# The samples' B and C rows reach all partitions by a store to DRAM and a broadcast load, in place of products with the identity

## The chip, the cores and the metric

The kernel runs on one core of a Trainium2 chip, as one launch. The metric is the device time of one launch in microseconds (us). A NeuronCore has five engines that run their own instruction streams and meet at semaphores: TensorE (PE in the profile, with its weight loads as PEld), VectorE (DVE), ScalarE (ACT), GpSimd (POOL) and SyncE (SP). SyncE, ScalarE and GpSimd also issue DMAs; the transfers of all three run on the same 16 DMA engines. In the profile q1 is the DMA queue of SyncE, q10 that of ScalarE and q0 that of GpSimd.

## The reference

One layer of a decoder: adaLN and a norm, one wide input projection, an attention branch and a Mamba-2 branch, their gated merge, and an expert mixer. It is computed for a prompt of 512 tokens and for 8 sequences ("samples") of one token each. The change lies in the Mamba-2 step of the 8 samples. With t = 1 the scan is one step for each sample:

```python
xbc, new_conv = causal_conv(xbc_raw, conv_state, conv_w, conv_b)
xs, bm, cm = jnp.split(xbc, [D_INNER, D_INNER + SSM_GROUPS * D_STATE], axis=-1)
dt = jax.nn.softplus(dt_raw + dt_bias)
a = -jnp.exp(a_log)
...
h_new = jnp.exp(acs[:, -1])[..., None, None] * h + jnp.einsum('bjgn,bjgr,bjgrp->bgrpn', bc, to_end, xc)
y = y_diag + y_off        # one token: C . h_new
y = y + d_skip[:, None] * xs
```

So for each of the 8 samples, each of 2048 inner channels c and each of 128 state entries n: h[c, n] = decay[c] * h[c, n] + dt[c] * x[c] * B[g, n], and y[c] = sum over n of h[c, n] * C[g, n], with g one of 4 groups of 512 channels. B and C of one sample are 4 x 128 numbers each.

## The kernel before

The program is a chain of blocks, each a function with one instruction stream for each engine; all engines meet at the end of a block. The block that matters is `sample_scan`, which in the profiled execution runs from about 211 to 435 us. It stands between `convolution` and `prompt_scan`, and no engine starts the next block before all have ended this one.

Two jobs share the block.

**The projection.** 32 chunks of 128 output columns of the input projection are computed (`CHUNKS`; c counts them from 0 to 31). A chunk's weights (512 KB) pass through four engines. SyncE loads them into one of two buffers (`ProjectionWeights.load`, L376), and for chunk c it waits until VectorE has read chunk c - 2. GpSimd rounds them to the high part (`round`, L386), into one of four buffers, and for chunk c waits until product c - 4 is done. VectorE takes the difference as the low part (`lower`, L346). TensorE then makes the product of 48 matmuls (`product`, L352 to L354). ScalarE drains PSUM to `out` (L1400) and stores it to DRAM (L1402). PSUM has two buffers for this. The weights of chunks 0 and 1 are there when the block begins.

**The samples' step.** VectorE first works out dt and the decays (L1473 to L1496), with `lower` of chunks 2, 3, 4 and 5 put in between. After chunk 6 TensorE spreads rates over the partitions (L1449). Then come 8 sequences b, one for each sample, tied to chunk `at` = 8 + 3b. The channels lie on the partitions, and a state (1 MB) is one of two buffers `st`. For sequence b VectorE does in this order: a copy of the B and C columns of the sample, each broadcast along 128 free elements, to `wide` (L1507); `lower` up to chunk at + 1; the decay of the state (L1510); B times dt x, reading B from PSUM, in 4 instructions (L1514); the add to the state (L1517); `lower` of chunks at + 2 and at + 3; state times C, again from PSUM (L1522); the sum (L1526). TensorE makes the rows of B and C: after product `at` it multiplies `wide`, 8 blocks of 128 x 128, by the identity into `psB` (L1458), so that every partition holds every n. It waits for `wide`, and for the last reader of `psB` (L1522 of b - 1).

GpSimd, which also does the rounding, issues the transfers of the states on its own queue. After it has rounded chunk at - 1 it issues the store of state b - 2 (L1419), waits until that has landed, waits until L1522 of b - 2 is over, issues the load of state b (L1422), and only then goes on to round chunk `at`. At the block's end it issues the last two stores (L1425) and the store of `acs` (L1427), and rounds two chunks for the next block.

The code is written out by hand; nothing is planned by costs. The lines that set this order on GpSimd:

```python
if c + 1 in sequence_at:
    b = sequence_at[c + 1]
    if b >= NB:
        pool.wait_ge(updated, b - NB + 1)
        pool.dma_start(view_out[b - NB], st[:, b % NB]).then_inc(stored[b % NB], 16)
        pool.wait_ge(stored[b % NB], 16 * (b // NB))
        pool.wait_ge(summed, b - NB + 1)
    pool.dma_start(st[:, b % NB], view_in[b]).then_inc(st_in[b % NB], 16)
```

## Time and profile before

| | us |
|---|---|
| times of three runs | 3112.91, 3120.83, 3123.15 |
| median | 3120.83 |
| the profiled execution: its own time | 3083.35 |
| its span in the profile | 3081.6 |
| TensorE busy in the span | 2408.8 |
| VectorE busy in the span | 2060.7 |
| GpSimd busy in the span | 1373.3 |
| the block `sample_scan` | about 211 to 435 |

The span is what the profile covers of the execution; its own time is that of the launch. All durations below come from this one execution, and its time lies 1.2% under the median of the three runs. A row of the timeline reads: start, duration, engine, line, operation, result<-operands, and in brackets how long the engine had been idle and what ended that. A matmul of the projection is counted as one instruction of 128 x 260. A name such as `stp_st` is the tile `st` of `sample_scan`, `inp_w` the weight buffers, `frt_x` the tile `S["x"]`, and `keep_proj` a DRAM tensor.

### The profile page before, as it was taken

How to read it: one execution, taken by the hardware profiler on the slowest of the kernel's cores; microseconds unless marked ns; L12 is line 12 of the kernel's file. 1: busy time of each engine (PE TensorE's matmuls, PEld its weight loads, DVE VectorE, ACT ScalarE, POOL GpSimd, SP SyncE). 2: the span in 40 equal slices, each digit the busy share in tenths (PEclk: the TensorE clock that was granted, in tenths of full speed). 3: DMA queues.
4: the chain of work that ended last, by engine and by line, in shares of the span. 5: the costliest groups of instructions: out<-in, count | busy, mean ns of one | idle time of the engine just before them, and what ended most of it. 6: DMA issues, size and time to landing. Idle time of an engine off the chain costs nothing.

```text
span 3081.6 us, 39960 instructions
## 1 busy us (share of the span) xinstructions
PE 2408.8 (78%) x13145; PEld 1907.6 (62%) x13145; DVE 2060.7 (67%) x4028; ACT 979.6 (32%) x3734; POOL 1373.3 (45%) x1183
## 2 busy tenths in 40 slices
PE   6999989969899868777787878878788877882442
PEld 4999988834466534466676677766677766671220
DVE  4675879845401189975685677758677766787777
ACT  3330122232400022134443444344353434441010
POOL 1122322110000047764565666647566654676665
PEclk9999999989999989978888989889898988895666
DMA  6335765260165489996797788869879787798997
GB/s 191 91 88 168 219 180 134 83 198 14 33 195 186 175 290 400 380 339 255 262 349 287 287 311 288 327 242 343 327 271 340 270 311 265 269 382 311 388 344 288
DMA packets 375277, 776.69 MB, mean 252 GB/s; under 512 B 48625, under 2 KB 181538, under 8 KB 375033
## 3 DMA queue, kind: packets, MB, share of 16 engines
q0 software_dynamic: 155568, 566.17, 50.1%
q1 hardware_dynamic: 198378, 183.33, 19.1%
q10 hardware_dynamic: 21124, 24.63, 2.6%
q8 instruction: 105, 1.72, 0.2%
q14 instruction: 102, 0.84, 0.1%
HBM read 744.85 MB, written 29.37 MB: 251 GB/s over the span
## 4 chain that ended last, share of the span: by engine, by line
PE 31%; another core or an unknown queue 8%; issue 7%; DVE 7%; DMA 7%; ACT 5%; SPq 2%; POOL 1%; ACTq 0%; DVEq 0%; POOLq 0%
PE mix_pair L352 7%; PE mix_pair L354 7%; PE mix_pair L353 6%; DMA mix_u<-in_peer_u,mix_ids 2%; DVE mix_u L2658 2%; DVE mix_acc L2545 2%; ACT mix_pair L2362 2%; PE mix_pair L2127 2%; PE mix_pair L2164 2%; DMA pag_kpe<-in_cache_kpe 1%; DMA all_shared<-in_peer_keys 1%; PE mix_pair L2196 1%; PE mix_pair L2095 1%; PE mix_pair L2151 1%
## 5 line engine op out<-in xcount | busy, mean ns | idle before, releaser
L2056 POOL DMA_INDIRECT mix_v<-in_peer_v,mix_ids x512 | 624.5, 1220 | 429.2 <-PE mix_pair L2164 254.1
L2658 DVE CUSTOM_DVE_ANT_0 mix_u<-mix_u,mix_h 128x1024 f32<-128x1024 f32 x512 | 623.7, 1218 | 172.6 <-DMA mix_u<-in_peer_u,mix_ids 154.0
L2049 POOL DMA_INDIRECT mix_u<-in_peer_u,mix_ids x512 | 578.9, 1131 | 357.5 <-DVE mix_dots L2658 167.3
L2545 DVE SCALAR_TENSOR_TENSOR mix_acc<-mix_v,mix_coef,mix_acc 128x1024 f32<-128x1024 f32 x452 | 579.1, 1281 | 0.0
L352 PE MATMUL mix_pair<-pag_wx_hi,pag_ckvT_hi 128*128 128x384 f32 (+3 forms) x1536 | 559.0, 364 | 16.6 <-issue 16.6
L354 PE MATMUL mix_pair<-pag_wx_hi,pag_ckvT_lo 128*128 128x384 f32 (+3 forms) x1536 | 520.4, 339 | 13.8 <-issue 13.5
L353 PE MATMUL mix_pair<-pag_wx_lo,pag_ckvT_hi 128*128 128x384 f32 (+3 forms) x1536 | 522.4, 340 | 9.9 <-issue 9.6
L2362 ACT ACTIVATE mix_pair<-mix_pair 128x128 f32<-128x128 f32 x1024 | 270.7, 264 | 636.7 <-PE mix_pair L354 314.2
L352 PEld LDWEIGHTS mix_pair<-pag_wx_hi,pag_ckvT_hi 128*128 128x128 f32 x1536 | 315.3, 205 | 29.8 <-issue 23.0
L353 PEld LDWEIGHTS mix_pair<-pag_wx_lo,pag_ckvT_hi 128*128 128x128 f32 x1536 | 314.7, 205 | 23.7 <-issue 18.0
L354 PEld LDWEIGHTS mix_pair<-pag_wx_hi,pag_ckvT_lo 128*128 128x128 f32 x1536 | 313.6, 204 | 15.0 <-issue 14.9
L386 POOL CAST inp_w_hi<-inp_w 128x1024 fp32r<-128x1024 f32 x73 | 108.8, 1490 | 376.7 <-DMA inp_w<-in_w_in 292.9
L2362 ACT ACTIVATION_READ_ACCUMULATOR mix_pair<-mix_pair 128x1 f32 x1024 | 192.5, 188 | 0.0
L2164 PE MATMUL mix_pair<-mix_v,mix_diag 128*128 128x512 f32 x224 | 122.1, 673 | 84.4 <-DMA mix_v<-in_peer_v,mix_ids 52.2
L2031 POOL IOTA mix_count_i<- 128x16 int32 x1 | 0.1, 135 | 381.3 <-POOLq L88 381.3
L352 PE MATMUL stp_ps<-inp_h_hi,inp_w_hi 128*128 128x260 f32 x512 | 148.1, 289 | 14.8 <-DVE inp_w_lo L346 9.1
L2127 PE MATMUL mix_pair<-all_ident,pag_ckv 128*128 128x128 f32 x272 | 51.1, 320 | 128.4 <-ACT pag_ckvT_lo L2351 76.2
L354 PE MATMUL stp_ps<-inp_h_hi,inp_w_lo 128*128 128x260 f32 x512 | 146.3, 286 | 0.0
L353 PE MATMUL stp_ps<-inp_h_lo,inp_w_hi 128*128 128x260 f32 x512 | 146.1, 285 | 0.0
L2346 ACT ACTIVATE pag_ckvT_hi<-mix_pair 128x512 fp32r<-128x512 f32 x128 | 76.2, 595 | 177.5 <-PE mix_pair L2129 73.5
L1679 DVE TENSOR_TENSOR mrg_gate<-mrg_psB,mrg_gate 128x520 f32<-128x520 f32 x8 | 5.6, 700 | 185.2 <-PE mrg_psB L1640 185.2
L2127 PEld LDWEIGHTS mix_pair<-all_ident,pag_ckv 128*128 128x128 f32 x272 | 35.4, 162 | 142.1 <-issue 115.7
(542 smaller groups left out, 4817.2 us busy)
## 6 DMA issues: line engine op xcount, KB each, us to landing
inp_w<-in_w_in SPq DMA_DIRECT2D x72, 512.0 KB, 4.4
pag_ckv<-in_cache_ckv SPq DMA_DIRECT2D x68, 256.0 KB
mrg_w_ada<-in_w_ada SPq DMA_DIRECT2D x8, 2048.0 KB, 10.2
chs_wq<-in_peer_wq SPq DMA_DIRECT2D x11, 1024.0 KB
all_shared<-in_cache_ckv SPq DMA_DIRECT2D x40, 256.0 KB
keep_proj<-stp_out ACTq DMA_DIRECT2D x32, 260.0 KB
ada_w_ada<-in_w_ada SPq DMA_DIRECT2D x4, 2048.0 KB, 9.4
stp_st<-in_state_ssm POOLq DMA_DIRECT2D x8, 1024.0 KB, 7.2
```

What stands on the lines that cost most here:

```text
L352: pe.matmul(out, w_hi, x_hi, start=first, stop=False)
L353: pe.matmul(out, w_hi, x_lo, start=False, stop=False)
L354: return pe.matmul(out, w_lo, x_hi, start=False, stop=last)
L386: pool.tensor_copy(self.hi[:, c % 4], self.w[:, c % 2]).then_inc(self.rounded, 1)
L2049: pool.indirect_dma_start(u[:, x % UR, :], None, u_rows, bass.IndirectOffsetOnAxis(at, 0)).then_inc(u_in[x % UR], 16)
L2056: pool.indirect_dma_start(v[:, y % VR, :], None, v_rows, bass.IndirectOffsetOnAxis(at, 0)).then_inc(v_in[y % VR], 16)
L2127: pe.matmul(psT[:, k * P:(k + 1) * P], page_rows(r)[:, k * P:(k + 1) * P], K["ident"][:, :], start=(k == 0), stop=(k == KL - 1), is_transp ...
L2164: last = pe.matmul(psV[:, c, :], diag[:, d % 2, :], v[:, r, c * 512:(c + 1) * 512], start=(x == first_on_pe[t]), stop=(x == last_on_pe[t]))
L2346: act.activation(ckvT_hi[:, g % 2].rearrange("p k n -> p (k n)"), psT, ACT.Copy).then_inc(copied, 1)
L2362: last = act.activation(psN[j][:, at:at + NOPE], psN[j][:, at:at + NOPE], ACT.Square, accum_out=ss[:, b % 2, t, h:h + 1])
L2545: dve.scalar_tensor_tensor(acc[:, :], v[:, r, :], c, acc[:, :], ALU.mult, ALU.add).then_inc(v_used[r], 1)
L2658: dve.tensor_tensor_reduce(u[:, r, :], u[:, r, :], h2[:, t % 2, :], 1.0, 0.0, ALU.mult, ALU.add, dots[:, t % 2, slot:slot + 1]).then_inc(u ...
```

## The change

The 8 x 4 x 2 rows of B and C are first stored, all at once, to a DRAM tensor (the tensor `gate`, which is not in use at that time). SyncE does this at the start of the block, in 8 DMAs, one for each group of B and of C, before it loads the weights of chunk 2. `S["x"]` has n on the partitions and the samples along the free dimension, and the scratch has n along the row: so each element of 4 bytes goes to an address of its own. GpSimd, right behind the load of state b, issues a load of the 1024 numbers of sample b that gives every partition the same 4 KB. It goes to one of two buffers `bc`. Ahead of the first of these loads GpSimd waits for the 8 stores and for `ready`. VectorE reads B and C from `bc` in SBUF in place of `psB` in PSUM and waits for the load in place of the products. The copy to `wide` (L1507), the products with the identity (L1458) and their waits are gone.

```diff
+        psS = m.ps("psS", [P, KI, NR_])
+        bc = m.sb("bc", [P, NB, 2, G, N])
...
         @block.sync
             sp.dma_start(rates_in[:, 2 * TS:], A["d_skip"].rearrange("l h -> h l")).then_inc(loaded, 16)
+            for q in range(2 * G):
+                sp.dma_start(bc_dram[:, q, :].rearrange("b n -> n b"), S["x"][:, XB + q, TP:T], allow_slow_non_contiguous=True).then_inc(bc_stored, 16)
             W.load(sp, FIRST + 2, LAST_C + 2)
...
         @block.gpsimd
                     pool.dma_start(st[:, b % NB], view_in[b]).then_inc(st_in[b % NB], 16)
+                    if b == 0:
+                        pool.wait_ge(ready, 1)
+                        pool.wait_ge(bc_stored, 16 * 2 * G)
+                    pool.dma_start(bc[:, b % NB].rearrange("p j g n -> p (j g n)"), bc_dram[b].rearrange("q n -> (q n)").unsqueeze(0).to_broadcast([P, 2 * G * N])).then_inc(bc_in[b % NB], 16)
...
         @block.tensor
-                if c in sequence_at:
-                    b = sequence_at[c]
-                    pe.wait_ge(widened, b + 1)
-                    if b:
-                        pe.wait_ge(summed, b)
-                    for j in range(2):
-                        for g in range(G):
-                            last = pe.matmul(psB[:, j, g * P:(g + 1) * P], wide[:, G * j + g, :], K["ident"][:, :], start=True, stop=True)
-                    last.then_inc(bc_made, 1)
...
         @block.vector
-                dve.tensor_copy(wide[:, :, :], S["x"][:, XB:XB + 2 * G, TP + b:TP + b + 1].to_broadcast([P, 2 * G, P])).then_inc(widened, 1)
                 lower_to(at + 2)
...
-                dve.wait_ge(bc_made, b + 1)
+                dve.wait_ge(bc_in[b % NB], 16 * (b // NB + 1))
...
-                    last = dve.tensor_tensor(tmp[:, ks, :], psB[:, 0, g * P:(g + 1) * P].rearrange("p (a n) -> p a n", a=1).to_broadcast([P, 4, N]),
+                    last = dve.tensor_tensor(tmp[:, ks, :], bc[:, b % NB, 0, g:g + 1, :].to_broadcast([P, 4, N]),
...
-                                             psB[:, 1, g * P:(g + 1) * P].rearrange("p (a n) -> p a n", a=1).to_broadcast([P, 4, N]), ALU.mult)
+                                             bc[:, b % NB, 1, g:g + 1, :].to_broadcast([P, 4, N]), ALU.mult)
```

SyncE's queue at the start of the block: the stores to the scratch (`keep_gate`) stand between the small loads and the 32 weight loads.

```order
 L1384 DMA stp_a_log<-in_a_log 32x1
 L1385 DMA stp_rates_in<-in_d_skip 32x1
+L1387 DMA keep_gate<-frt_x 128x8x1 x8
 L376 DMA inp_w<-in_w_in 128x8x128 [waits inp_lowered] x32
 L1344 UNCONDITIONAL_BRANCH
```

What moved: every weight load of the block is now issued behind eight DMAs of 128 x 8 elements each.

GpSimd around the second and third sequence, before: three roundings (`CAST`) stand for the three chunks of a sequence, and the state's store and load follow the first of the next three.

```order
L1422 DMA stp_st<-in_state_ssm 128x16x128
L386 CAST inp_w_hi<-inp_w 128x1024 [waits inp_multiplied,inp_w_in0]
L386 CAST inp_w_hi<-inp_w 128x1024 [waits inp_multiplied,inp_w_in1]
L386 CAST inp_w_hi<-inp_w 128x1024 [waits inp_multiplied,inp_w_in0]
L1419 DMA out_ssm_s<-stp_st 128x16x128 [waits stp_updated]
L1422 DMA stp_st<-in_state_ssm 128x16x128 [waits stp_summed,stp_stored0]
L386 CAST inp_w_hi<-inp_w 128x1024 [waits inp_multiplied,inp_w_in1]
```

The same place on GpSimd in the changed kernel:

```order
L1424 DMA stp_st<-in_state_ssm 128x16x128
L1428 DMA stp_bc<-keep_gate 128x1024
L386 CAST inp_w_hi<-inp_w 128x1024 [waits inp_multiplied,inp_w_in0]
L386 CAST inp_w_hi<-inp_w 128x1024 [waits inp_multiplied,inp_w_in1]
L386 CAST inp_w_hi<-inp_w 128x1024 [waits inp_multiplied,inp_w_in0]
L1421 DMA out_ssm_s<-stp_st 128x16x128 [waits stp_updated]
L1424 DMA stp_st<-in_state_ssm 128x16x128 [waits stp_summed,stp_stored0]
L1428 DMA stp_bc<-keep_gate 128x1024
```

What moved: one more DMA issue stands between the state's load and the next rounding.

## Rows read from the trace of the kernel before

**Rows 1.** the page, busy time: us, share of the span, instructions
```profile
PE 2408.8 (78%) x13145; PEld 1907.6 (62%) x13145; DVE 2060.7 (67%) x4028; ACT 979.6 (32%) x3734; POOL 1373.3 (45%) x1183
```

**Rows 2.** stretches: us, busy PE, PEld, DVE, ACT, POOL, clock, DMA, GB/s
```profile
210.00:214.00 4.00, 2.30 (x10) 2.33 (x11) 0.00 (x0) 1.28 (x1) 0.00 (x0) 0.50 0.17 33
214.00:218.00 4.00, 4.00 (x26) 4.00 (x26) 2.42 (x3) 1.48 (x3) 0.84 (x1) 0.72 0.99 258
340.00:380.00 40.00, 37.50 (x314) 37.14 (x313) 33.73 (x31) 3.62 (x6) 12.63 (x10) 1.00 0.76 220
```

**Rows 3.** groups, 214 to 440 us: busy, mean ns, idle before, releaser
```profile
L1514 DVE TENSOR_TENSOR stp_tmp<-stp_psB,stp_dtx 128x512 f32<-128x512 f32 x32 | 19.9, 684 | 29.9 <-PE stp_psB L1458 29.9
...
L1458 PE MATMUL stp_psB<-all_ident,stp_wide 128*128 128x128 f32 x128 | 15.6, 275 | 0.0
```

**Rows 4.** waits of 205 to 445 us: us in total, times, longest
```profile
POOL stp_st L1422 <- DMA out_ssm_s<-stp_st: 35.7, 6, 6.8
DVE stp_tmp L1514 <- PE stp_psB L1458: 29.9, 8, 9.4
...
PE stp_ps L352 <- DVE inp_w_lo L346: 9.1, 8, 1.6
```

**Rows 5.** timeline of ScalarE: start, us, instruction, idle before, releaser
```profile
225.52 0.60 ACT L1400 ACTIVATE stp_out<-stp_ps 128x520 f32<-128x520 f32 x1 [5.13 <-PE stp_ps L354]
...
349.15 0.60 ACT L1400 ACTIVATE stp_out<-stp_ps 128x520 f32<-128x520 f32 x1 [6.57 <-PE stp_ps L354]
...
354.89 0.60 ACT L1400 ACTIVATE stp_out<-stp_ps 128x520 f32<-128x520 f32 x1 [5.14 <-PE stp_ps L354]
...
362.42 0.60 ACT L1400 ACTIVATE stp_out<-stp_ps 128x520 f32<-128x520 f32 x1 [6.92 <-PE stp_ps L354]
```

**Rows 6.** timeline of VectorE, same columns
```profile
219.90 2.36 DVE L346 TENSOR_TENSOR inp_w_lo<-inp_w,inp_w_hi 128x1024 fp32r<-128x1024 f32 x2
...
275.36 2.48 DVE L1514 TENSOR_TENSOR stp_tmp<-stp_psB,stp_dtx 128x512 f32<-128x512 f32 x4 [9.39 <-PE stp_psB L1458]
...
336.31 2.48 DVE L1514 TENSOR_TENSOR stp_tmp<-stp_psB,stp_dtx 128x512 f32<-128x512 f32 x4 [2.99 <-PE stp_psB L1458]
...
435.05 0.29 DVE L1529 TENSOR_TENSOR frt_x<-stp_dtx,stp_y 128x128 f32<-128x128 f32 x1
```

**Rows 7.** timeline of GpSimd, same columns
```profile
217.16 1.04 POOL L386 CAST inp_w_hi<-inp_w 128x1024 fp32r<-128x1024 f32 x1 [19.27 <-DMA inp_w<-in_w_in]
...
329.00 1.05 POOL L386 CAST inp_w_hi<-inp_w 128x1024 fp32r<-128x1024 f32 x1 [0.92 <-DMA inp_w<-in_w_in]
...
337.37 1.16 POOL L1422 DMA_DIRECT2D stp_st<-in_state_ssm  x1 [6.22 <-DMA out_ssm_s<-stp_st]
338.52 1.05 POOL L386 CAST inp_w_hi<-inp_w 128x1024 fp32r<-128x1024 f32 x1
...
411.06 1.29 POOL L386 CAST inp_w_hi<-inp_w 128x1024 fp32r<-128x1024 f32 x1 [0.67 <-DMA inp_w<-in_w_in]
...
425.11 0.55 POOL L1427 DMA_DIRECT2D keep_acs<-frt_acs  x1
```

**Rows 8.** timeline of SyncE's queue, same columns
```profile
212.97 212.14 SPq L376 DMA_DIRECT2D inp_w<-in_w_in  x32
...
621.25 0.38 SPq L1549 DMA_DIRECT2D frt_g_ssm<-in_g_ssm  x1
```

**Rows 9.** q1, 622.2 to 624.1 us (4-byte loads): packets, MB, share
```profile
q1 hardware_dynamic: 2064, 0.01, 57.1%
```

**Rows 10.** q1, 673.7 to 674.8 us (256-byte stores), same columns
```profile
q1 hardware_dynamic: 544, 0.13, 60.3%
```

**Rows 11.** q1, 100 to 190 us (512-byte weight loads), same columns
```profile
q1 hardware_dynamic: 16640, 7.87, 34.5%
```

**Rows 12.** q0, 300 to 420 us; weight loads there: KB, us to landing
```profile
q0 software_dynamic: 3189, 12.28, 35.8%
...
inp_w<-in_w_in SPq DMA_DIRECT2D x18, 512.0 KB, 5.0
```

More of the change, by code:

```diff
@@ L1333, in _, with sample_scan @@
                 dve.tensor_copy(state_out[:, q % 2, :], bank_of(TT, q)[:, :]).then_inc(out_copied, 1)
-def sample_scan(nc, A, K, S, W, FIRST, h_hi, h_lo, proj, acs_dram, outs):
+def sample_scan(nc, A, K, S, W, FIRST, h_hi, h_lo, proj, acs_dram, bc_dram, outs):
     ORDER = 9
@@ L1363, in sample_scan @@
         y = m.sb("y", [P, KI, TS])
-        psS, psB = m.ps("psS", [P, KI, NR_]), m.ps("psB", [P, 2, 512])
-        wide = m.sb("wide", [P, 2 * G, P])
+        psS = m.ps("psS", [P, KI, NR_])
+        bc = m.sb("bc", [P, NB, 2, G, N])
         x = S["dt_raw"]
         s, s2, p_ = (tmp[0:SH].rearrange("p k n -> p (k n)")[:, j * T:(j + 1) * T] for j in range(3))
-        e = wide[0:SH].rearrange("p g n -> p (g n)")[:, 0:T]
+        e = bc[0:SH].rearrange("p b j g n -> p (b j g n)")[:, 0:T]
         st_in = [m.sem(f"st_in{b}") for b in range(NB)]
         stored = [m.sem(f"stored{b}") for b in range(NB)]
-        set_, spread, widened, bc_made, decayed, updated, summed, dtx_made = (m.sem(n) for n in (
-            "set", "spread", "widened", "bc_made", "decayed", "updated", "summed", "dtx_made"))
+        bc_in, bc_stored = [m.sem(f"bc_in{b}") for b in range(NB)], m.sem("bc_stored")
+        set_, spread, decayed, updated, summed, dtx_made = (m.sem(n) for n in ("set", "spread", "decayed", "updated", "summed", "dtx_made"))
         block = ctx.enter_context(nc.Block())
@@ L2726, in step @@
                     convolution(nc, A, K, S, W, at_conv, h_hi, h_lo, D_["proj"], outs, held)
-                    sample_scan(nc, A, K, S, W, at_step, h_hi, h_lo, D_["proj"], D_["acs"], outs)
+                    sample_scan(nc, A, K, S, W, at_step, h_hi, h_lo, D_["proj"], D_["acs"],
+                                D_["gate"].rearrange("t p n -> (t p n)")[0:TS * 2 * G * N].rearrange("(b q n) -> b q n", b=TS, q=2 * G), outs)
                 prompt_scan(nc, A, K, S, W, at_scan, h_hi, h_lo, D_["proj"], D_["acs"], outs, shared)
```

## The prediction

> **What bounds the kernel now.** First the page: TensorE is busy for 78% of the span [rows 1], but the blocks follow one another, so only the block `sample_scan` (211 to 435 us) counts, and what it saves or loses passes to the end at full size. Then the busy time by stretch: in 340 to 380 us, two sequences of the samples' step, TensorE is busy for 37.5 of 40 us and VectorE for 33.7, and the DMA engines are busy for 0.76 of the time [rows 2]. TensorE bounds, with VectorE close behind. Then the waits: VectorE waits 29.9 us in 8 pieces for the products with the identity, TensorE 9.1 us for low parts of weights, and GpSimd 35.7 us in 6 pieces for state stores to land [rows 3]. Last the timelines. ScalarE's drains show TensorE's pace: 349.15 to 354.89 is one product, 5.74 us; 354.89 to 362.42 is one product with the identity products of a sequence, 7.53 us [rows 4]. GpSimd's roundings at 329.00 and 411.06 are four sequences apart [rows 5]: one sequence takes 82.06 / 4 = 20.5 us, though three products are only 17.2.
>
> **What is removed.** On TensorE the 64 identity products (128 records [rows 6]) cost 7.53 - 5.74 = 1.79 us for each sequence, 8 x 1.79 = 14.3 us on the path. The 9.1 us of stalls arise because VectorE was held at L1514 and came late with its low parts; with it running ahead they can go as well. So TensorE's path can shorten by 14.3 + 9.1 = 23.4 us at most. On VectorE go the waits (9.39 us in the first sequence, about 3.0 in the others [rows 7]) and the copy to `wide`, some 0.7 us each; VectorE is then busy some 17 us for each sequence, about TensorE's 17.2, so it doesn't bind by itself. Reading B and C from SBUF in place of PSUM I take at no change: 684 ns for 512 elements [rows 6] leaves little to win, and the product stays one of two tensors.
>
> **What is late next: GpSimd's loop.** With VectorE no longer held, this chain closes on itself once a sequence, read off the timeline [rows 5]: rounding of chunk at + 2 starts, 329.00; it ends (1.0 us) and the state's store is issued; the next load is issued when that has landed, 337.37, so 8.4 us for both; that issue takes 1.15 us; the next rounding starts at 338.52. New behind it is the issue of the `bc` load. It is bounded by 0.55 us (the store of `acs`, 32 partitions) and 1.16 us (a state's load, 2048 rows of 512 bytes) [rows 5]; I take 1.0, since it has 128 partitions. Then the rounding (1.05), the low part on VectorE (1.2, half of the 2.36 for two [rows 7]) and the next weights' way in: 217.16 - 212.97 = 5.0 us to landing beside the states [rows 8] and 0.2 to the rounding, 5.2 (217.16 - 212.97 = 4.2 us without them [rows 5, 9]). Sum: 8.4 + 1.15 + 1.0 + 1.05 + 1.2 + 5.2 = 18.0 us. The DMA engines carry more in less time: they are busy 0.76 x 20.5 = 15.6 us for each sequence, and a `bc` load adds 128 packets of 4 KB. At a state's packet time, 0.358 x 120 x 16 / 3189 = 0.215 us [rows 8], that is 128 / 16 x 0.215 = 1.7 us, so 17.3 busy out of 18. Stores and loads will land later for it; I put 0.7 us on the cycle and take 18.7 (17.6 to 20.5). The `bc` load itself is hidden: it is issued a whole sequence ahead of its use.
>
> What this loop saves: 9.4 us in the first sequence, 3.0 us of waiting in the last, and 20.5 - 18.7 = 1.8 us in each of 6 between, 10.8: together 23.2 us, what TensorE's path gives too. **Gain inside the sequences: 23 us.** A shorter cycle gives no more, since TensorE caps it; at 20.5 us it is 12.4.
>
> **What is added at the start: the stores to the scratch.** SyncE issues 8 DMAs of 1024 elements, at 0.38 us each like that of `g_ssm` [rows 9], 3 us. They are 8 x 1024 = 8192 elements of 4 bytes. The weights of chunk 2 stand behind them on the same queue [rows 9], so their landing moves back by the time S that the 16 engines need for the 8192. No row shows 4-byte stores to DRAM. The nearest: 4-byte loads to SBUF, 0.571 x 1.9 x 16 / 2064 = 8.4 ns of an engine each [rows 10], so S = 4.3 us; 256-byte stores to DRAM, 0.603 x 1.1 x 16 / 544 = 19.5 ns [rows 11], S = 10.0; 512-byte weight rows, 0.345 x 90 x 16 / 16640 = 29.9 ns [rows 12], S = 15.3; and far off, a state's packet, 215 ns [rows 8], S = 110. I take 19.5 ns, the only store into DRAM of small pieces: **S = 10 us**.
>
> TensorE has products 0 and 1 ahead of it, and begins product 2 at about 225.4 (the drain of product 1 is at 225.52 [rows 4]). The low part of chunk 2 is ready at 219.90 + 1.2 = 221.1 [rows 7]. So 4.3 us of S are covered, and 5.7 are lost. A TensorE that stood for that long comes back at the lower clock: at the block's start the granted clock is 0.50 in 210 to 214 us and 0.72 in 214 to 218 [rows 2], 1.2 GHz for part of them, which costs 2.3 x 0.5 + 4 x 0.28 = 2.3 us. VectorE's chain for dt stands behind the same low parts and moves back by as much; what follows is tied to it and TensorE alike, so nothing is won back. **Loss at the start: 8 us.**
>
> Here the Trainium skill speaks against the change: "DMA: Bandwidth & Descriptors", section "Specifications", says that line rate needs at least 512 bytes and that below it the engine does a read-modify-write. The rows do not show a doubling: half the bytes cost 19.5 ns against 29.9 [rows 11, 12]. But no row shows pieces under 256 bytes going to DRAM, and by the rule each of the 8192 would be a load and a store.
>
> **The sum.** -23 + 8 = -15 us, against the profiled 3083.35. Put on the median of the runs, 3120.8 - 15 = **3106 us**. A difference of 0.3% (9.4 us) is about what a measurement of this kernel can tell from no change.
>
> **The rivals.**
> - *Cheap elements.* The stores go like the 4-byte loads, S = 4.3, just covered: -23 us, 3098. For it: nothing waits for a store's content. Against it: the loads write to SBUF, these to DRAM.
> - *Load and store for each element.* 8.4 + 19.5 = 27.9 ns, S = 14.3, start 12.3: -11 us, 3110. (This is what the page's rule would do here.)
> - *The loop doesn't speed up.* With the DMA engines near full, the state's store and the weights land so much later that a sequence stays at 20.5 us. Gain 12.4, start 8: -4 us, 3117. For it: 17.3 busy of 18 us is 0.96, where these rows show 0.76. Against it: waits of 35.7 us for stores [rows 3] were there at 0.76 with the engines idle a quarter of the time.
> - *Elements collide: slower.* The elements that share a 512-byte row of the scratch come from 128 partitions and all 16 engines. If they are written one after another, a store can take four times the 19.5 ns: 78 ns, S = 40, start 40 - 4.3 + 2.3 = 38, net +15 us, 3136. It turns into a loss from S = 27, that is 53 ns for each element. For it: the price is known for no such store. Against it: both small forms that the rows show stay under 20 ns.
>
> **How the numbers follow.** Forecast 36%; cheap 14%; load and store 12%; the loop 16%; collision 22%. The first two are faster by more than 9.4 us, but for some 4 points of the forecast's own spread; of the third a third is: faster 0.50. The rest of these and the loop give same 0.28; slower 0.22. The range must reach from the cheap case less some 5 us for the spread of the runs (3093) to the collision case (3136), beyond which lies about half of its 22%.
>
> **What would show it.** Right: in the changed profile no L1458; the first weight rounding of the block at about 217.2 + 10 = 227; a gap on TensorE of 5 to 6 us ahead of product 2 and a half clock behind it; one sequence 18 to 19 us; GpSimd's waits for stores still there, VectorE now waiting for roundings in place of `psB`; the block some 15 us shorter, everything behind it as before. Wrong: a first rounding later than 244 (S over 27) makes it a loss; a distance of roundings of 20.5 us makes it nothing; a wait of L1510 of the changed kernel for the `bc` load would mean that the load isn't hidden, which none of the cases has.

## The result, and the profile after

A note on reading: from its third group on, the prediction counts the groups of rows differently from the headings that they stand under:

| the prediction's | 1, 2 | 3 | 4 | 5 | 6 | 7 | 8 | 9 | 10 | 11 | 12 |
|---|---|---|---|---|---|---|---|---|---|---|---|
| heading | Rows 1, 2 | Rows 4 (waits) | Rows 5 (ScalarE) | Rows 7 (GpSimd) | Rows 3 (operations) | Rows 6 (VectorE) | Rows 12 (q0) | Rows 8 (SyncE) | Rows 9 (4-byte loads) | Rows 10 (256-byte stores) | Rows 11 (512-byte loads) |

"217.16 - 212.97 = 5.0" there should read 4.2; the 5.0 us is the landing time of Rows 12. By the prediction's own terms the loss begins at S = 25 (23 + 4.3 - 2.3), not 27. From here on the numbers in brackets are those of the headings.

| | us |
|---|---|
| predicted | 3106 (3093 to 3136) |
| the changed kernel, median of 42 runs | 3133.31 |
| the kernel before, median of 42 runs beside them | 3104.74 |
| ratio | 1.0069, 95% interval 1.0046 to 1.0093 |
| the changed kernel's profiled execution, its own time | 3154.42 |

Forecast was 15 us faster. It is slower, by 14 to 29 us by the interval and by 28.6 us between the medians. The two differ since single runs scatter by 2 to 3% and the ratio leaves the slower ones of both kernels out, the medians don't. The time lies inside the stated range all the same; that is luck, as the section on why the prediction was wrong shows.

Below, `sample_scan` is measured in the profiles from the issue of the store at L996 to that of the loads at L1162: 208.96 to 435.60 = **226.64 us** before, 209.07 to 478.49 = **269.42 us** after, +42.8 us. Where it went shows in four views of the changed kernel. SyncE's queue (start, us, instruction), beside [rows 8]:

```profile
213.08 35.49 SPq L1387 DMA_DIRECT2D keep_gate<-frt_x  x8
248.61 46.56 SPq L376 DMA_DIRECT2D inp_w<-in_w_in  x8
```

The 8 stores hold the queue for 35.5 us, so the weights behind them, issued at 212.97 before, go out at 248.61. GpSimd, same columns with the idle time before and its releaser, beside [rows 7]:

```profile
268.30 1.04 POOL L386 CAST inp_w_hi<-inp_w 128x1024 fp32r<-128x1024 f32 x1 [70.06 <-DMA inp_w<-in_w_in]
...
371.68 1.59 POOL L386 CAST inp_w_hi<-inp_w 128x1024 fp32r<-128x1024 f32 x1 [0.65 <-DMA inp_w<-in_w_in]
373.21 1.17 POOL L1421 DMA_DIRECT2D out_ssm_s<-stp_st  x1
380.48 1.16 POOL L1424 DMA_DIRECT2D stp_st<-in_state_ssm  x1 [6.10 <-DMA out_ssm_s<-stp_st]
381.63 0.56 POOL L1428 DMA_DIRECT2D stp_bc<-keep_gate  x1
382.19 1.05 POOL L386 CAST inp_w_hi<-inp_w 128x1024 fp32r<-128x1024 f32 x1
391.79 1.05 POOL L386 CAST inp_w_hi<-inp_w 128x1024 fp32r<-128x1024 f32 x1 [8.55 <-DMA inp_w<-in_w_in]
393.48 1.59 POOL L386 CAST inp_w_hi<-inp_w 128x1024 fp32r<-128x1024 f32 x1 [0.65 <-DMA inp_w<-in_w_in]
```

The first rounding comes at 268.30, before at 217.16: less the block's own shift of 0.11, the weights are 51.0 us late. That is the prediction's S (how much later the first weights behind the stores come), put there at 10 us. Further down is the sequence loop: the rounding of chunk at + 2 starts at 371.68 and the next sequence's at 393.48, 21.8 us apart (20.5 before, 18.7 forecast).

TensorE's timeline, the one row of product 2's start; then the waits of 205 to 480 us (us in total, times, longest), beside [rows 4]:

```profile
270.81 0.56 PE L352 MATMUL stp_ps<-inp_h_hi,inp_w_hi 128*128 128x260 f32 x1 [43.64 <-DVE inp_w_lo L346]
```

```profile
POOL inp_w_hi L386 <- DMA inp_w<-in_w_in: 168.6, 24, 70.1
DVE inp_w_lo L346 <- POOL inp_w_hi L386: 83.6, 15, 49.5
...
PE stp_ps L352 <- DVE inp_w_lo L346: 54.9, 6, 43.6
POOL stp_st L1424 <- DMA out_ssm_s<-stp_st: 36.7, 6, 7.3
```

TensorE stands for 43.6 us before product 2. VectorE's wait for `psB` is gone, as the change says, but in its place it waits for roundings: 83.6 us, 49.5 of them in one piece, so 34 us in the rest of the block against the 29.9 us that it waited for `psB`. Stretches (us, busy PE, PEld, DVE, ACT, POOL, clock, DMA, GB/s), beside [rows 2]:

```profile
236.00:268.00 32.00, 0.00 (x0) 0.00 (x0) 0.00 (x0) 0.00 (x0) 0.00 (x0) 0.50 0.61 40
...
340.00:380.00 40.00, 38.40 (x320) 38.02 (x318) 30.63 (x27) 5.52 (x8) 9.70 (x9) 1.00 0.82 251
```

For 32 us no engine computes and the granted clock is 0.50 (1.2 GHz), with the DMA engines at 0.61.

VectorE's products with B and C read from SBUF now. The group over the whole block (busy, mean ns), beside L1514 of [rows 3], and two groups of four from VectorE's timeline:

```profile
L1510 DVE TENSOR_TENSOR stp_tmp<-stp_bc,stp_dtx 128x512 f32<-128x512 f32 x32 | 22.3, 757 | 0.3
```

```profile
311.97 3.34 DVE L1510 TENSOR_TENSOR stp_tmp<-stp_bc,stp_dtx 128x512 f32<-128x512 f32 x4
...
332.26 2.50 DVE L1510 TENSOR_TENSOR stp_tmp<-stp_bc,stp_dtx 128x512 f32<-128x512 f32 x4
```

Four of them take 2.49 to 2.50 us where GpSimd rounds nothing beside them, as from PSUM (2.48). The 5 of 16 groups beside which a rounding ran for 0.9 to 1.5 us took 3.2 to 3.3 us, so the mean is 757 ns against 684. In the kernel before, a rounding ran beside these products for at most 0.3 us, and they always took 2.47 to 2.49; whether reads from PSUM would be held up as well, no run shows.

### The profile page after: what moved, and what is told of

Same layout as the page of the kernel before. It is cut to its first block, busy times and chain, and to the rows that moved or that the text cites. A ratio compares the mean times of both kernels' runs of the same rounds, so it can differ in the third digit from the quotient of the medians.

```text
span 3152.7 us, 39714 instructions
## 1 busy us (share of the span) xinstructions
PE 2411.6 (76%) x13017; PEld 1915.0 (61%) x13017; DVE 2057.9 (65%) x4020; ACT 979.8 (31%) x3734; POOL 1378.8 (44%) x1191
## 3 DMA queue, kind: packets, MB, share of 16 engines
q0 software_dynamic: 156720, 570.36, 49.5%
q1 hardware_dynamic: 206698, 183.36, 19.7%
## 4 chain that ended last, share of the span: by engine, by line
PE 28%; issue 9%; another core or an unknown queue 8%; DVE 7%; DMA 6%; ACT 5%; POOL 1%; SPq 0%; ACTq 0%; POOLq 0%; DVEq 0%
PE mix_pair L352 6%; PE mix_pair L354 6%; PE mix_pair L353 6%; DMA mix_u<-in_peer_u,mix_ids 4%; DVE mix_acc L2541 3%; DVE mix_u L2654 2%; ACT mix_pair L2358 2%; PE mix_pair L2123 2%; PE mix_pair L2160 2%; PE mix_pair L2192 1%; PE mix_pair L2091 1%; PE mix_pair L2147 1%; PE mix_pair L2130 1%; PE mix_pair L2062 1%
## 5 line engine op out<-in xcount | busy, mean ns | idle before, releaser
L352 PE MATMUL mix_pair<-pag_wx_hi,pag_ckvT_hi 128*128 128x384 f32 (+3 forms) x1536 | 561.5, 366 | 10.3 <-issue 10.2
L354 PE MATMUL mix_pair<-pag_wx_hi,pag_ckvT_lo 128*128 128x384 f32 (+3 forms) x1536 | 521.6, 340 | 16.5 <-issue 16.3
L353 PE MATMUL mix_pair<-pag_wx_lo,pag_ckvT_hi 128*128 128x384 f32 (+3 forms) x1536 | 523.9, 341 | 12.4 <-issue 12.3
L352 PEld LDWEIGHTS mix_pair<-pag_wx_hi,pag_ckvT_hi 128*128 128x128 f32 x1536 | 316.2, 206 | 26.8 <-issue 19.0
L352 PE MATMUL stp_ps<-inp_h_hi,inp_w_hi 128*128 128x260 f32 x512 | 153.5, 300 | 62.0 <-DVE inp_w_lo L346 54.9
L346 DVE TENSOR_TENSOR inp_w_lo<-inp_w,inp_w_hi 128x1024 fp32r<-128x1024 f32 x73 | 91.1, 1250 | 93.9 <-POOL inp_w_hi L386 93.4
L352 PEld LDWEIGHTS stp_ps<-inp_h_hi,inp_w_hi 128*128 128x128 f32 x512 | 104.3, 204 | 62.2 <-issue 62.2
```

The lines of the kernel that those rows point to most:

```text
L346: dve.tensor_tensor(lo, x, hi.bitcast(F32), ALU.subtract).then_inc(lo_made, 1)
L352: pe.matmul(out, w_hi, x_hi, start=first, stop=False)
L353: pe.matmul(out, w_hi, x_lo, start=False, stop=False)
L354: return pe.matmul(out, w_lo, x_hi, start=False, stop=last)
```

## The experiments

Three theories. **Stores**: the 4-byte stores cost about 100 ns of a DMA engine each and not 19.5, and the weights behind them starve TensorE. **Loop**: GpSimd's loop doesn't get shorter, so the gain inside the sequences stays small. **The broadcast loads** as the culprit is the rival. "Block" is `sample_scan`'s length as above, with its difference from the 226.64 us of before, and S the delay of the first rounding against 217.16, less the block's shift. "ns of an engine each" is S x 16 divided by the number of pieces: a delay shared out over the 16 engines, not a time for which they were seen busy. Ratios are to the kernel before, with 95% intervals; blocks come from one profile of each kernel.

### The stores alone, and the loads alone

Before, plus the 8 stores and a wait that they are done; nothing reads them:

```diff
+            for q in range(2 * G):
+                sp.dma_start(bc_dram[:, q, :].rearrange("b n -> n b"), S["x"][:, XB + q, TP:T], allow_slow_non_contiguous=True).then_inc(bc_stored, 16)
...
+            sp.wait_ge(bc_stored, 16 * 2 * G)
```

> The kernel before with the 8 element stores to the scratch added at the place where the changed kernel has them (and a wait for them at the end of SyncE's stream); nothing reads the scratch, the identity products stay. Theory: the stores' own time, some 50 us at about 100 ns of a DMA engine for each element, stands ahead of the weights of chunk 2 and is nearly the whole loss. Then the first weight rounding of the block comes at about 268 us in place of 217, TensorE stands for about 44 us ahead of product 2, and the block is 42 to 46 us longer than the block of before. Rival: the loss comes from the broadcast loads and the waits they bring, and the stores are drained beside other work; then this kernel's block is at most 10 us longer.

Block 208.85 to 486.13 = 277.28, **+50.6 us**; ratio 1.0156 (1.0080 to 1.0233). First rounding, GpSimd's timeline:

```profile
270.74 1.03 POOL L386 CAST inp_w_hi<-inp_w 128x1024 fp32r<-128x1024 f32 x1 [72.72 <-DMA inp_w<-in_w_in]
```

S = 53.7 us: the stores do it alone. The block lies 5 us above the 42 to 46 expected, since S is 54 and not 50.

After, without the stores; the broadcast loads read a weight's rows, so the samples' B and C are other numbers:

```diff
-            for q in range(2 * G):
-                sp.dma_start(bc_dram[:, q, :].rearrange("b n -> n b"), S["x"][:, XB + q, TP:T], allow_slow_non_contiguous=True).then_inc(bc_stored, 16)
...
-                    pool.dma_start(bc[:, b % NB]..., bc_dram[b]...
+                    pool.dma_start(bc[:, b % NB]..., bc_dram[b % 4]...
```

> The changed kernel without the stores: the broadcast loads read 4 KB rows of an input (b_ada) in place of the scratch, so the samples' B and C are other numbers and the samples' results are not the reference's; all else is as in the changed kernel. Theory of the prediction: without the start's loss the block is 23 us shorter than before, with 18.7 us between the roundings of one sequence and the next. Rival, from the changed kernel's profile (roundings 21.8 us apart in its middle): the weight loads now run beside the state's load and the broadcast load and land later, so a sequence takes 20.5 to 22 us and the block is 5 to 13 us shorter.

Block 209.64 to 429.57 = 219.93, **-6.7 us**, first rounding at 217.74; ratio 1.0014 (0.9970 to 1.0059). The delay at the start is gone, and what the rest of the change brings is 7 us and not 23: the state stores are (413.49 - 305.05) / 5 = 21.7 us apart, by the same count 20.4 before (the five sequences between the second store and the first behind the loop). The second failed term stands here by itself.

### Four times the stores

```diff
+            for r in range(4):
+                if r:
+                    sp.wait_ge(bc_stored, 16 * 2 * G * r)
+                for q in range(2 * G):
...
```

> As the run with the stores alone, but the 8 stores are issued four times, each round waiting for the one before. Theory: the price is one of each element and is no artefact of the profiler, so both in the profile and in the timed runs the kernel is about 4 x 50 = 200 us slower than before, less the 4 us that are covered (190 to 210). Rival: the profiler's own records slow small DMAs down; then the timed runs show much less, near 4 x 25 = 100 us, since the changed kernel's block was 41 us longer in the profile and its timed runs only 21 us slower.

Block 420.88, +194.2; ratio 1.0651 (1.0576 to 1.0725), some 203 us. The two runs without the profiler took 3298 and 3324 us against a median of 3119 before, 179 and 205 us more, so the profiler doesn't make the price. The first rounding at 415.97 gives (415.97 - 270.74) / 3 = 48.4 us for 8192 stores: 48.4 x 16 / 8192 = **94.5 ns** of an engine each.

### What makes a store dear: its neighbours

The same stores as in the first experiment, with the destination spread out, or as runs, or loads of 4 bytes in their place:

```diff
-  bc_dram[:, q, :].rearrange("b n -> n b")          # 4 bytes, adjacent
+  bc_dram[:, q, :, 0:1].rearrange("b n a -> n (b a)")   # a = 2, 4, 8, 16: 8, 16, 32, 64 bytes apart
...
+  bc_dram[q]                                        # [n, b]: 1024 runs of 32 bytes
...
+  sp.dma_start(spare[:, q, :], bc_dram, allow_slow_non_contiguous=True)   # 8192 loads of 4 bytes
```

> The kernel before with the 8 element stores alone, but each element goes to a 64-byte line of its own (16 elements apart) in place of 4 bytes beside the next. Theory of the collision (the prediction's slower rival): elements that share a line are written one after another, so apart they are cheap, as the 4-byte loads: 8 to 20 ns of an engine each, the first weight rounding at 221 to 227 us. Rival: the price is that of any store of 4 bytes to DRAM, some 95 to 105 ns; then the first rounding stays at 265 to 275 us.

> The kernel before with 8 stores of the same 32 KB, laid out as they lie in SBUF: each partition writes its 8 samples as one run of 32 bytes, 1024 runs in place of 8192 elements; nothing reads them. Price of a store by its number: 1024 x 100 ns / 16 = 6.4 us, the first weight rounding at 222 to 224 us. Rival, price by bytes: as with single elements, 268 us.

> The kernel before with 8 DMAs of 1024 elements of 4 bytes in the other direction, from an input to a spare tile, at the same place in SyncE's queue. Theory: loads of 4 bytes cost 8.4 ns of an engine as in the trace of before, so 4 to 5 us for the 8192: first weight rounding at 221 to 223 us, and nothing lost on TensorE. Rival: 1024-element DMAs cost SyncE or the engines as much in either direction; then it is at 260 us or later.

> The kernel before with the element stores alone, elements 32 bytes apart (64 bytes apart cost 15.6 us in all, 4 bytes apart 51 to 54). If two stores collide when they fall in one line of 64 bytes, pairs collide and the price is between, 18 to 30 us; if the line is 32 bytes, it is 15 to 17 us as with 64.

> Before with the 8 stores of 1024 elements alone, the elements 8 bytes apart in the scratch (adjacent: 50.6 us longer in `sample_scan`, some 100 ns an element of one of 16 engines; 32 bytes apart: 27 ns; 64 bytes apart: 30 ns). If elements within a line of 32 bytes or more collide by count (8 to a line adjacent, 4 here, 1 at 32 bytes), the price falls with that count: between 27 and 100 ns, around 60 to 70 ns, S = 30 to 36 us, block 26 to 32 us longer than before's 226.64. If what collides is every write that covers less than some line, whatever the neighbours are, it stays at 100 ns until the spacing reaches that line: S about 50, block 48 to 52 us longer.

> As the one with 8 bytes, now 16 bytes apart. By the count of elements in a line of 32 bytes (2): 35 to 50 ns, S = 18 to 25 us, block 14 to 21 us longer than before's. By the rule that any neighbour within the line is enough: about 100 ns, 48 to 52 us longer. If the line is only 16 bytes, no collision: 27 to 30 ns, 9 to 12 us longer.

| destination | queue held, us | first rounding | S, us | ns of an engine each | block |
|---|---|---|---|---|---|
| adjacent (stores alone) | 34.7 | 270.74 | 53.7 | 104.9 | +50.6 |
| 8 bytes apart | 28.8 | 259.83 | 42.3 | 82.7 | +40.7 |
| 16 bytes apart | 16.5 | 239.13 | 21.2 | 41.3 | +17.1 |
| 32 bytes apart | 7.0 | 231.73 | 13.9 | 27.1 | +9.4 |
| 64 bytes apart | 6.4 | 231.26 | 15.6 | 30.5 | +12.7 |
| 1024 runs of 32 bytes | 3.75 | 220.78 | 3.8 | 60 a run | -1.0 |
| 8192 loads of 4 bytes | 5.1 | 223.48 | 5.4 | 10.5 | +0.1 |

The rows of SyncE behind the first column, of the kernels with 8, 16 and 64 bytes:

```profile
213.30 28.78 SPq L1388 DMA_DIRECT2D keep_x<-frt_x  x8
```

```profile
213.76 16.49 SPq L1388 DMA_DIRECT2D keep_x<-frt_x  x8
```

```profile
211.45 6.38 SPq L1388 DMA_DIRECT2D keep_x<-frt_x  x8
```

The first column is part of S: as long as SyncE is held by the 8 DMAs, the weights wait. For the runs of 32 bytes and for the loads it is nearly all of it (3.75 of 3.8 us, 5.1 of 5.4), so their 60 and 10.5 ns are upper bounds of what the engines need.

The same 8192 elements from the same places cost a little over a quarter once they no longer share 32 bytes. The price falls with the number of elements in 32 bytes (8, 4, 2, 1), so the theory that any neighbour is enough falls: it had 100 ns for 8 and for 16 bytes. At 8 bytes the 82.7 is above the 60 to 70 that a price in proportion gives; at 64 bytes the 30.5 lies under that of any shared spacing, but above the 8 to 20 that had been expected. The spread ones went to another scratch tensor (`x1`); since the price changes in steps within it, the tensor isn't the cause. With the distance the stretch of DRAM that is written grows too, and no run holds that fixed: that it is the shared 32 bytes fits all seven rows, but is an inference from them. Why such writes hold one another up, no run shows; the distance from which they don't is between 16 and 32 bytes, each from one profile (the adjacent case gave S = 48.6, 51.0 and 53.7 in three kernels).

The last two rows also say how steady the block of the kernel before is: with a delay of 4 to 5 us, which TensorE's products ahead cover, it is 225.67 and 226.77 us against 226.64.

By the Trainium skill, "DMA: Bandwidth & Descriptors", section "Specifications", every write below 512 bytes is a read and a write. The stores that stand apart agree in size: 27 to 30 ns, where the prediction put a load and a store at 27.9; that they read first, no run shows. It gives no reason for the step from there to 100. The 32-byte runs are under 512 bytes as well; they are cheap since there are only 1024 of them.

### The stores on GpSimd's queue

After, with the 8 stores issued by GpSimd ahead of its first state load, so that SyncE's weights are not behind them in order:

```diff
+            for q in range(2 * G):
+                pool.dma_start(bc_dram[:, q, :].rearrange("b n -> n b"), S["x"][:, XB + q, TP:T], allow_slow_non_contiguous=True).then_inc(bc_stored, 16)
```

> The changed kernel with its 8 element stores issued by GpSimd at the block's start, ahead of its roundings, in place of SyncE ahead of the weights. Theory A: what costs is that the weights stand behind the stores in one queue; on a queue of their own the stores share the engines packet by packet, the weights of chunk 2 come at 218 to 230 us, and the block is 5 to 12 us shorter than before. Theory B: the engines are held by the stores whatever the queue (the store of product 0 by ScalarE also went slowly in the changed kernel), so the weights still come 30 to 50 us late.

Block 248.59, **+21.9 us**; ratio 1.0068 (0.9944 to 1.0192). GpSimd's timeline:

```profile
213.32 7.38 POOL L1412 DMA_DIRECT2D keep_gate<-frt_x  x8 [14.29 <-POOLq L974]
240.75 1.04 POOL L386 CAST inp_w_hi<-inp_w 128x1024 fp32r<-128x1024 f32 x1 [20.05 <-DMA inp_w<-in_w_in]
258.48 1.04 POOL L386 CAST inp_w_hi<-inp_w 128x1024 fp32r<-128x1024 f32 x1 [16.69 <-DMA inp_w<-in_w_in]
```

Weights on a queue of their own are still 22.4 us late and the next ones wait again, so neither theory holds: of the 51.0 us more than half goes with the order on SyncE's queue, 22.4 us stay without it. That what stays is the DMA engines, which both queues share, is the likely reading, but not shown: GpSimd also issues these stores in its own way (its queue has 198 packets in 213 to 250 us, where SyncE's had over 7000), so their price may be another.

### The rows turned by TensorE

After, but the rows are made by 8 transposes on TensorE, copied out by ScalarE and stored as 8 rows of 4 KB:

```diff
-                sp.dma_start(bc_dram[:, q, :].rearrange("b n -> n b"), ...
...
+                last = pe.transpose(psR[:, q // G, (q % G) * P:(q % G + 1) * P], S["x"][:, XB + q, TP:T], K["ident"][:, :])
...
+            act.activation(rows_bc[:, :, :], psR[:, :, :], ACT.Copy).then_inc(bc_rows, 1)
+            act.wait_ge(bc_rows, 1)
+            act.dma_start(bc_dram.rearrange("b (j g) n -> b j (g n)", j=2), rows_bc[:, :, :]).then_inc(bc_stored, 16)
```

> The changed kernel with another way to the scratch: TensorE turns the samples' B and C into rows (8 transposes of 128 x 8 ahead of product 0), ScalarE copies them from PSUM and issues one store of 8 rows of 4 KB. Theory: if the price lies in the 8192 elements of 4 bytes, this start costs under 2 us, the first weight rounding is back at 217 to 219 us, and the block is as long as without stores, within 3 us. Rival: if it is the wait for DRAM and the turn-around through it that costs, the block stays longer than before.

Block 208.96 to 423.61 = 214.65, **-12.0 us**, first rounding at 217.03; ratio 1.0004 (0.9961 to 1.0047). This is the change with its costly step mended, and it still gives half of the 23 us. What is missing is in GpSimd's loop. One sequence of it there:

```profile
323.05 1.50 POOL L386 CAST inp_w_hi<-inp_w 128x1024 fp32r<-128x1024 f32 x1 [7.54 <-DMA inp_w<-in_w_in]
324.50 1.17 POOL L1424 DMA_DIRECT2D out_ssm_s<-stp_st  x1
331.59 1.16 POOL L1427 DMA_DIRECT2D stp_st<-in_state_ssm  x1 [5.92 <-DMA out_ssm_s<-stp_st]
332.74 0.56 POOL L1431 DMA_DIRECT2D stp_bc<-keep_gate  x1
333.30 1.05 POOL L386 CAST inp_w_hi<-inp_w 128x1024 fp32r<-128x1024 f32 x1
...
344.18 1.37 POOL L386 CAST inp_w_hi<-inp_w 128x1024 fp32r<-128x1024 f32 x1 [5.86 <-DMA inp_w<-in_w_in]
```

The chain is the predicted one, link by link: 323.05 to 331.59 is 8.5 us (8.4 taken), the loads' issue 1.7 (2.15), the rounding 1.05. VectorE's low part runs from 334.38 to 335.6, and the next weights are rounded at 344.18, 8.6 us later, where 5.2 was taken (before, the two low parts of 341.76 end at 344.1 and the next rounding starts at 349.18, 5.1 us). Over all six sequences this way in takes 8.2 us (7.5 to 8.6; 7.8 in a second profile), in the kernel before 5.5 (5.0 to 6.4), and from the rounding to the load's issue 8.4. So the sum of the prediction comes out at 8.4 + 1.7 + 2.3 + 8.2 = 20.6 us, which is what was measured; the 3.0 us on the way in of the weights are what it lacked.

In this version 13 of the 16 groups of four products with B and C have a rounding beside them and take 3.2 to 4.2 us, 51.0 us for all of them against 39.7 before. They are not in the chain above; whether they lengthen it elsewhere wasn't tried.

### Who makes the weights late

Four edits: no `bc` load after sample 1 (samples 2 to 7 then use the rows of samples 0 and 1); GpSimd rounds chunk `at` ahead of its wait for the state's store; the state loads of samples 2 to 7, or the state stores of samples 0 to 5, cut to 16 of each row's 128 numbers.

```diff
+                    if b < NB:
                         pool.dma_start(bc[:, b % NB]...
...
+                if c in sequence_at and sequence_at[c] >= NB:      # after W.round of chunk c
+                    pool.wait_ge(stored[b % NB], 16 * (b // NB))
...
+                        pool.dma_start(st[:, b % NB, :, 0:16], view_in[b][:, :, 0:16])
...
+                        pool.dma_start(view_out[b - NB][:, :, 0:16], st[:, b % NB, :, 0:16])
```

> The kernel with the rows made by TensorE (block 12.0 us shorter than before, stores of states 20.6 us apart), with the broadcast loads left out for samples 2 to 7: these use the rows of samples 0 and 1 again, so the results of 6 samples are not the reference's. Theory A: it is the broadcast load that slows the weights beside it (8.6 us from low part to the rounding of the chunk two on, against 5.2 before); without it that is 6 to 7 us, a sequence takes 18.5 to 19.5 us and the block is 20 to 24 us shorter than before. Theory B: it is the state's load, which TensorE's waits held apart from the weights in the kernel before; then a sequence stays at 20 to 20.6 us and the block is 12 to 15 us shorter.

> The kernel with the rows made by TensorE, and GpSimd rounds chunk at before it waits for the store of state b - 2 and loads state b (it stood behind that wait before). Theory: the loop rounding, store, wait, load, rounding, low part, weights is the bound of a sequence; with the wait taken out of it VectorE's 17 us or TensorE's 17.2 us bound, a sequence takes 17.2 to 18.5 us and the block is 20 to 28 us shorter than before. Rival: the DMA engines bound (0.84 busy in the kernel it is made from, over 20.6 us); then a sequence takes 19.5 us or more and the block is at most 17 us shorter.

> The version with the rows turned by TensorE (its `sample_scan` was 12.0 us shorter than before's, its sequences 20.6 us apart), with the state loads of samples 2 to 7 cut to 16 of each row's 128 numbers (64 bytes in place of 512, the same count of pieces; those samples' states are then partly old numbers). The step in question: the prediction said 18.7 us a sequence, the runs gave 20.2 to 21.8. Theory A: the state's load and the weights of the next chunk run side by side on the 16 DMA engines, and that makes the weights late (8 to 9 us from GpSimd's rounding of one chunk to the rounding of the next, where before had 5.1). Cut short, the weights land after about 5 us again, the roundings are 17.5 to 18.5 us apart, and `sample_scan` is 12 to 17 us shorter than e3's block of 214.65, so 198 to 203 us. Theory B: the total of bytes isn't the matter; the issue of 2048 pieces holds things, and that stays: weights still 8 us, sequences 20 us or more, block 212 to 215.

> The same version as a start, with whole state loads, but the state stores of samples 0 to 5 cut to 16 of each row's 128 numbers (the rest of those outputs isn't written). It asks whether the loop is held by the wait for the store to land, as the prediction's sum has it (8.4 us from a rounding to the load's issue). If the loop is one chain, a store that lands some 3 to 4 us sooner takes that off each of 5 or 6 sequences: 16.5 to 17.5 us of chain, TensorE's own 17.2 us then bounds, and the block is 12 to 18 us shorter than 214.65, 197 to 203 us. If instead the weights' own way in is what sets the pace (its 8 us are there whenever the state's load is), the gain is 0 to 6 us, 209 to 215.

| | state stores apart, us | block | ratio |
|---|---|---|---|
| rows by TensorE | 20.6 | 214.65 | 1.0004 (0.9961 to 1.0047) |
| two `bc` loads only | 20.3 | 214.20 | 0.9970 (0.9927 to 1.0012) |
| rounding first | 21.5 | 225.02 | 0.9995 (0.9962 to 1.0027) |
| short state loads | 19.1 | 206.00 | 0.9878 (0.9802 to 0.9953) |
| short state stores | 19.7 | 211.09 | none |

The `bc` loads are not it (block 0.4 us shorter), though without them the DMA engines' share in 300 to 400 us falls from 0.84 to 0.76, that of before. So a fuller DMA by itself doesn't make the weights late. The state's load does, for the most part: with short ones the way in of the weights takes 6.3 us over six sequences (4.6 to 7.9) and not 8.2, and the block is 8.7 us shorter; 12 to 17 had been expected. So it makes 1.9 of the 2.7 us that 8.2 lies above 5.5; the other 0.8 stay open. (The ratio of this version, 0.9878, is some 37 us, the block only 20.6; that is not explained.)

With short stores the time from the rounding to the load's issue falls by 1.8 us to 6.6, and the way in of the weights is 7.9, but a sequence is only 0.9 us shorter: VectorE, busy elsewhere, now gets later to the low part that frees the buffer, which ends 3.5 us after its rounding starts and not 2.3. GpSimd's timeline of that kernel, and VectorE's:

```profile
326.41 1.16 POOL L1427 DMA_DIRECT2D stp_st<-in_state_ssm  x1 [3.62 <-DMA out_ssm_s<-stp_st]
...
337.84 1.05 POOL L386 CAST inp_w_hi<-inp_w 128x1024 fp32r<-128x1024 f32 x1 [8.27 <-DMA inp_w<-in_w_in]
```

```profile
328.70 3.08 DVE L346 TENSOR_TENSOR inp_w_lo<-inp_w,inp_w_hi 128x1024 fp32r<-128x1024 f32 x2
```

Rounding first made it worse, where 17.2 to 18.5 us a sequence had been expected: GpSimd was free early, then waited 9.15 us for weights that were under way beside the state and the `bc` rows (9.0 us to landing, 6.2 with rows by TensorE). So a wait taken out of the chain came back in the landing times of its transfers.

The same move in the kernel before:

> Control: the kernel before with the same move of GpSimd's rounding alone, identity products and all. TensorE bounds there with 17.2 + 1.8 = 19.0 us for a sequence, and its stalls of 9.1 us are for low parts that are late since VectorE waits for the products; so 1 to 1.4 us of the 20.5 go at most, and the block is 0 to 9 us shorter. If it is shorter by as much as the kernel above, the change has no part in that gain.

Block 222.11, -4.5 us; ratio 1.0052 (1.0003 to 1.0100). TensorE's stalls at L352 fall from 9.1 to 4.7 us and the wait for `psB` falls from 29.9 to 22.1 us; the block's 4.5 us don't show in the time, which came out 0.5% longer, with the interval just clear of 1. What makes it longer lies outside the block and isn't explained; it is a warning against reading a block's few us from ratios.

### From the block to the whole

> The changed kernel once more, with nothing edited. Its profiled `sample_scan` was 42.8 us longer than before's, but over 42 runs of each the ratio was 1.0069 [1.0046, 1.0093], 14 to 29 us. Theory A: the block's length repeats within 3 us (266 to 273 us here) and the whole kernel's medians differ by 25 to 45 us, so the loss of the block reaches the end and the ratio's smaller middle comes from the spread of the runs. Theory B: the block's length varies from run to run by 10 us or more (the weights' landing after the stores moves), and the profiled one was a long one: here 245 to 262 us. Theory C: the block repeats at 269, and the medians differ by 20 us or less: something behind the block gives half of it back, and a second profile should show the stretch behind the block shorter than before's 2646 us.

> The version with the rows turned by TensorE once more, with nothing edited: its `sample_scan` was 12.0 us shorter than before's in the profile, its time 1.0004 [0.9961, 1.0047] of before's over 3 rounds. If the block's gain reaches the end, 5 rounds give a ratio of about 0.996 (12 of 3040 us) and the block is 213 to 217 us again. If it is given back behind the block, the ratio is 1.000 with the block as short as before.

The changed kernel: block 207.49 to 468.45 = 260.96 (+34.3), S = 48.6 us, state stores 20.6 apart; medians 3061.92 against 3032.90, +29.0, ratio 1.0104 (1.0048 to 1.0160). The delay at the start repeats; the sequences' length varies (20.6 and 21.8 us). For the block that is theory B's case, for the medians theory A's: the difference reaches the end. Rows by TensorE: block 216.55 (-10.1), ratio 0.9986 (0.9937 to 1.0035), which doesn't tell the two outcomes apart. The reason is what stands behind the block; stretches of equal place in the kernel, in the changed kernel's two profiles (columns as above), the last 1900 us:

```profile
1243.00:3152.00 1909.00, 1371.14 (x6848) 1113.15 (x6846) 1383.35 (x2741) 696.81 (x3235) 1160.49 (x988) 0.83 0.84 308
```

```profile
1243.00:3031.00 1788.00, 1321.22 (x6822) 1077.10 (x6822) 1371.74 (x2721) 696.38 (x3228) 1149.76 (x980) 0.85 0.88 326
```

The same code takes 1909 and some 1798 us (the second starts 10 us later in it). A gain of 10 us in a block can't be told from nothing beside that. In the profiles it can: the block of rows by TensorE was 214.65 and 216.55 us, that of the kernel before and of the two that hardly alter it 225.67 to 226.77. That the version with rows by TensorE is faster as a whole is not shown.

## Why the prediction was wrong, point by point

- **The price of a store.** The term that failed: "I take 19.5 ns, the only store into DRAM of small pieces". It is 95 to 105 ns, S 48.6 to 53.7 us. The row it came from writes whole pieces of 256 bytes, so it could not show what happens between neighbours. The slower rival had the mechanism, as far as the runs show it (elements that share a line held one another up), and the sign (a first rounding later than 244); its factor of four on 19.5 ns gave 78, and it was five. Its line was 512 bytes; it is between 16 and 32.
- **The loss at the start.** 8 us forecast. The drain of product 2 is at 278.60, before at 231.26: 47.2 us later, less the shift of 0.11. By the prediction's own steps it is 51.0 - 4.3 + 2.3 = 49.0, so the term was right but for S. Most of the missing 1.8: VectorE took up the first low part 1.1 us after the rounding (268.30 to 269.44), before 2.7 us (217.16 to 219.90), and the lower clock cost 2.05 us at most (270.81 to 278.60 for a product of 5.74).
- **The gain inside.** 23 us forecast; 42.8 - 47.2 = -4.4 in the profile of the result, -45.7 + 34.3 = -11.4 in its second profile, -6.7 without the stores, -12.0 with rows by TensorE. The step that failed is "the next weights' way in ... 5.2": it is 8.2 with rows by TensorE, and most of the difference goes when the state's load beside it is short. "The loop doesn't speed up" at 20.5 us and 12.4 us of gain is what came. The 0.7 us put on the cycle for contention should have been 2.6 (20.6 against the sum of 18.0), though the load on the DMA engines was foreseen: 17.3 us busy a sequence, and 0.84 x 20.6 is 17.3.
- **TensorE's side.** The products and their 1.79 us are gone, as forecast. In the version with rows by TensorE its drains are 5.74 us apart for eleven chunks in a row, 272.78 to 330.18; then the loop catches it, and one drain comes 10.6 us after the last (348.60 to 359.18).
- **At no change.** B and C from SBUF: right only where no rounding runs beside the products; with one the four take 3.2 to 4.2 us and not 2.5. The `bc` load hidden: right, no wait for it and no effect when left out. Its issue: 0.56 us, 1.0 taken.
- **Load and store for each element.** 27.9 ns: the size that elements that stand apart have (27 to 30), and the smaller part of the price here.
- **The chances.** 22% stood on the side that came, and the range ended 15 us above the median of before. The medians lie 29 us apart; that 3133 is under 3136 is luck, due to the later median of before (3104.74 in place of 3120.83).

## What to carry to other kernels

A store that scatters 4-byte elements so that neighbours in DRAM come from different partitions cost about 100 ns of a DMA engine for each here; turn the tile on TensorE first, or lay the scratch out so that each partition writes a run (the 32-byte runs cost 3.8 us in place of 50; what the broadcast load would then cost, reading single elements, wasn't run). Whatever stood behind such a scatter on its queue waited for all of it, and another queue helped only by half. A chain that another wait has hidden must be costed with its own transfers side by side: once it bounds, a landing time in it is that beside the chain's other transfers, not that of the row before.

## What the runs showed of the hardware

- 4-byte stores to DRAM: 95 to 105 ns of an engine (S x 16 / 8192) when adjacent, 83, 41 and 27 to 31 at 8, 16 and 32 or more bytes apart; 4-byte loads 10.5 ns at most.
- VectorE's product of two SBUF operands (4 x 128x512 f32): 2.5 us alone, 3.2 to 4.2 us where GpSimd rounds in SBUF beside it for 0.9 to 1.8 us.
- The price is not even over the time. SyncE's queue in the changed kernel (packets, MB, share of 16 engines) in 213 to 222, in 222 to 238 and in 238 to 248 us:

```profile
q1 hardware_dynamic: 2780, 0.01, 42.4%
```

```profile
q1 hardware_dynamic: 1843, 0.01, 99.5%
```

```profile
q1 hardware_dynamic: 2533, 0.01, 17.2%
```

That is 0.424 x 9 x 16 / 2780 = 22 ns a packet at first, then 138 ns, then 11 ns. In the middle stretch q10, with ScalarE's store of 260 KB, stands at 60.1% beside the 99.5%, more than one whole together, so the times of packets overlap there and 138 ns isn't what one packet costs. The first packets look like the 256-byte stores of [rows 10]; the jam comes later. ScalarE's store was issued at 220.65, just ahead of it; whether it has a part in it wasn't tried.
- TensorE's last matmul of product 1 ends at 227.18 in the trace, yet ScalarE drains it only at 233.63, with 13.01 us of idle time whose releaser the trace gives as "remote". The same idle time is there in every version whose elements are adjacent (13.0 to 14.9 us, on GpSimd's queue too) and at 8 bytes apart (8.9), and in none at 16 bytes or more, with runs, with loads or without the stores. It goes with the jam, cost nothing (TensorE had no weights), and what holds ScalarE stays unexplained.
